# Seven block products instead of eight for thirteen column pairs of the first FFN's input product

## The diff under test

Pairs 5 to 17 of the first FFN now use the seven block products as well. The helpers get the FFN's number `f`; buffers for the token sums of the first FFN lie in memory that is free in that stage; the sum and split operations are those that the second FFN has. In each mixed pair of the first FFN ScalarE scales the two pieces of `w_ada` between its other operations (`ada_piece`), GpSimd's adds stay as they were, and VectorE turns and reduces the accumulator after every second pair (`rows_of`). VectorE and ScalarE also make the four token sums and their splits once, during pairs 1 to 3. Pairs 0 to 4 and 18 to 21 stay plain.

The core of the diff (ScalarE's and VectorE's `mixed_pair` else only get `f`; three more sums of the kind of `sum_3` are left out):

```diff
-MIX_0, MIX_LAST = 5, KF - 1
+MIX_0, MIX_LAST = (5, 5), (17, KF - 1)
...
+LAST_MIX_STEP = MIX_LAST[0] // 2
...
-    return f == 1 and (not is_static(i) or MIX_0 <= 2 * i + jj <= MIX_LAST)
+    return not is_static(i) or MIX_0[f] <= 2 * i + jj <= MIX_LAST[f]
...
+            t4_lo_0 = []
+            for half, (t, name) in enumerate((("full_0", "t1"), ("t_sum_0", "t2"))):
+                sb(f"in_gap{half}", [P, 8, S], stack=s)
+                staged = sb(t, [P, 4, QUAD, S // 2], stack=s)
+                sb(f"in_gap{half + 2}", [P, 1, S], stack=s)
+                t4_lo_0.append(sb(f"t4_lo_in{half}", [P, QUAD // 2, S // 2], f32r, stack=s))
+                t_pair = [sb(f"{name}_in_{e}", [P, QUAD, S // 2], f32r, stack=s) for e in ("hi", "lo")]
+                if half:
+                    t_sum_0, (t2_hi_0, t2_lo_0) = staged, t_pair
+                else:
+                    full_0, (t1_hi_0, t1_lo_0) = staged.rearrange("p a k n -> p (a k n)").rearrange(
+                        "p (k n) -> p k n", k=KD), t_pair
+            sb("ada_gap", [P, ROWS * 8 * P + PIECE], stack=s)
+            t4_hi_0 = [sb(f"t4_hi_in{half}", [P, QUAD // 2, S // 2], f32r, stack=s) for half in range(2)]
+            t3_lo_0 = sb("t3_lo_in", [P, QUAD, S // 2], f32r, stack=s)
...
+        s2 = raw[:, :, KD, :], s2_1
+        s3 = (raw[:, :, KD + 1, :], raw[:, :, KD + 2, :]), (s3_even, acc_rows.rearrange("p (k n) -> p k n", n=P))
...
-                if mixes(int(phase == F2_IN), i, u // 2):
+                f = int(phase == F2_IN)
+                if phase in (F1_IN, F2_IN) and mixes(f, i, u // 2):
                     if u % 2:
                         sp.wait_ge(lo_ready, phase + 4 * i + u)
                     else:
-                        sp.wait_ge(mix_step, stepped(i, u // 2, "s4_lo"))
+                        sp.wait_ge(mix_step, stepped(f, i, u // 2, "s4_lo"))
                 elif phase == F2_OUT and i >= 1 and u == 0:
                     sp.wait_ge(mix_step, out_step(i, "s4_lo"))
...
+            def ada_piece(j, jj, k):
+                ada_scale(ada_raw[:, k], ROWS * (2 * (1 - jj) + k), (ada_in[k], 16 * j))
...
                 if not last:
                     act.wait_ge(unit_done, n + 1)
+                    act.activation(w_hi[:, mix_a[f], low_half, :], raw[:, next_a, low_half, :], ACT.Copy).then_inc(hi_ready, 1)
+                if f == 0:
+                    ada_piece(j, jj, 0)
+                act.wait_ge(mix_ps, product_done(f, i, jj, "p5"))
+                act.wait_ge(g_lo_ready, KF * f + j)
+                snapshot(f, work[:, 1, halves[1]], z)
...
                 if not last:
+                    sum_hi(f, i, jj + 1, "s4")
+                if f == 0:
+                    ada_piece(j, jj, 1)
                 act.wait_ge(unit_done, n + 2)
+                snapshot(f, work[:, 1, halves[0]], x)
+                halves_hi(f, phase, i, jj + 1)
...
-                        if f and is_static(i) and i == 1:
-                            tokens_hi(((0, 2), (1, 3))[jj])
+                        if is_static(i) and i == 1:
+                            tokens_hi(f, ((0, 2), (1, 3))[jj])
...
+            def full_tokens(f):
                 for k in range(0, KD, 2):
-                    dve.tensor_tensor(full[:, k:k + 2, :], u_hi[:, k:k + 2, :].bitcast(f32),
+                    dve.tensor_tensor(full[f][:, k:k + 2, :], u_hi[:, k:k + 2, :].bitcast(f32),
                                       u_lo[:, k:k + 2, :].bitcast(f32), ALU.add).then_inc(t_step, 1)
...
+            def sum_3(f, i, jj):
+                a, b = raw_pair(f, jj)
+                dve.wait_ge(raw_in[((F1_IN, F2_IN)[f] + 2 * jj + 1) % RAW], raw_mix(f, 2 * jj + 1, i))
+                dve.tensor_tensor(s3[f][jj % 2], a[:, top, :], b[:, top, :], ALU.subtract).then_inc(weights_summed, 1)
...
+            def rows_of(i, jj):
+                if jj == 1 and (not is_static(i) or 0 < i < KF // 2 - 1):
+                    ada_rows(i - 1)
+                if jj == 1 and is_static(i) and i == 0:
+                    full_tokens(0)
...
+                            mixed_pair(f, phase, i, jj)
+                            if f == 0:
+                                rows_of(i, jj)
...
-                for i in laps(pe, KF // 2, 3 if f else 1):
+                for i in laps(pe, KF // 2, 3, 1 if f else KF // 2 - LAST_MIX_STEP):
                     for jj in range(2):
                         j = 2 * i + jj
                         if not is_static(j) or f or j >= 2:
                             pe.wait_ge(glu_ready, KF * f + j - 1)
                         if mixes(f, i, jj):
-                            mixed_pair(phase, i, jj)
```

More of the change, by code:

```diff
@@ L138, in mixes, with nth, pairs_mixed @@
 def mixes(f, i, jj):
-    return f == 1 and (not is_static(i) or MIX_0 <= 2 * i + jj <= MIX_LAST)
-def nth(i, jj, steps, name, before):
-    return 2 * len(steps) * i + (len(steps) * (jj - MIX_0) + before + steps.index(name) + 1)
-def counted(i, jj, name, first, steps, last):
+    return not is_static(i) or MIX_0[f] <= 2 * i + jj <= MIX_LAST[f]
+def nth(f, i, jj, steps, name, before):
+    return 2 * len(steps) * i + (len(steps) * (jj - MIX_0[f]) + before + steps.index(name) + 1)
+def pairs_mixed(f):
+    return MIX_LAST[f] - MIX_0[f]
@@ L150, in counted @@
+def counted(f, i, jj, name, first, steps, last, former):
     j = 2 * i + jj if is_static(i) else None
-    if j == MIX_0 and name in first:
-        return first.index(name) + 1
+    before = len(first) + former
+    if j == MIX_0[f] and name in first:
+        return former + first.index(name) + 1
     if name + "+" in steps:
-        return nth(i, jj - 1, steps, name + "+", len(first))
-    return nth(i, jj, steps, name, len(first)) if j != MIX_LAST else \
-        nth(i, jj, steps, steps[0], len(first)) + last.index(name)
@@ L159, in copied @@
[L159 to L171, removed]
+        return nth(f, i, jj - 1, steps, name + "+", before)
+    return nth(f, i, jj, steps, name, before) if j != MIX_LAST[f] else \
+        nth(f, i, jj, steps, steps[0], before) + last.index(name)
+def copied(f, i, jj, name):
+    return counted(f, i, jj, name, FIRST_COPIES, MIX_COPIES, LAST_COPIES,
+                   f * (len(FIRST_COPIES) + len(MIX_COPIES) * pairs_mixed(0) + len(LAST_COPIES)))
@@ L297, in build @@
             sb("g_hi_gap", [P, KF - 10, S], stack=s)
-            full = sb("full", [P, KD, S], stack=s)
+            full_1 = sb("full", [P, KD, S], stack=s)
             sb("g_hi_gap2", [P, 1, S], stack=s)
@@ L367, in build @@
         halves = slice(0, S // 2), slice(S // 2, S)
-        t_hi, t_lo = (t1_hi, t2_hi, t3_hi, (t4_front[0], t4_back_hi)), (t1_lo, t2_lo, t3_lo, (t4_front[1], t4_back_lo))
+        t_hi = (t1_hi_0, t2_hi_0, t3_hi, tuple(t4_hi_0)), (t1_hi, t2_hi, t3_hi, (t4_front[0], t4_back_hi))
+        t_lo = (t1_lo_0, t2_lo_0, t3_lo_0, tuple(t4_lo_0)), (t1_lo, t2_lo, t3_lo, (t4_front[1], t4_back_lo))
+        full, t_sum = (full_0, full_1), (t_sum_0, t_sum_1)
         def pieces(t, n):
@@ L625, in load_late @@
                     .then_inc(ada_in[k], 16)
-            for i in laps(sp, KF // 2):
+            for i in laps(sp, KF // 2, 3, KF // 2 - LAST_MIX_STEP):
                 if is_static(i) and i == 0:
@@ L731, in ada_late @@
                     ins.then_inc(ada_step, 1)
-            for q in range(2 * KF - 2):
-                ada_late(q)
+            for j in range(1, KF):
+                for q in range(2 * j - 2, 2 * j):
+                    ada_late(q)
             for o in range(KD - 1):
@@ L821, in inverse_root, with ada_scale @@
                 act.activation(dst, dst, ACT.Exp, scale=-0.5).then_inc(done, 1)
-            def ada_scale(piece, row, arrived):
+            def ada_scale(piece, row, arrived, ns=range(ROWS)):
                 act.wait_ge(*arrived)
-                for n in range(ROWS):
+                for n in ns:
                     act.activation(piece[:, n], piece[:, n], ACT.Copy, scale=cond[:, row + n:row + n + 1]).then_inc(ada_scaled, 1)
@@ L897, in halves_hi, with sum_hi @@
-            def halves_hi(phase, i, jj):
-                if mixes(1, i, jj) or not is_static(i):
-                    act.wait_ge(sums_done, summed(i, jj, "s1"))
+            def sum_hi(f, i, jj, name):
+                slot, src = {"s2": (mix_a[f], s2[f][:, :, :]), "s4": (mix_b[f], raw_pair(f, jj)[0][:, low_half, :])}[name]
+                act.wait_ge(mix_step, stepped(f, i, jj, name))
+                quad_hi(f, w_hi[:, slot, extra, :], src)
+            def halves_hi(f, phase, i, jj):
+                if mixes(f, i, jj):
+                    act.wait_ge(weights_summed, summed(f, i, jj, "s1"))
@@ L910, in mixed_pair @@
                 j, n = 2 * i + jj, phase + 4 * i + 2 * jj
-                first, last = (is_static(i) and j == e for e in (MIX_0, MIX_LAST))
+                first, last = (is_static(i) and j == e for e in (MIX_0[f], MIX_LAST[f]))
                 x, z = mix_banks(jj)[0], mix_banks(jj)[2]
```

(85 more changed lines are left out.)

247 lines of the change are left out of this document (104 added, 143 removed).

## The computation

```python
D_MODEL, SEQ, D_FF, N_MOD = 1024, 512, 2816, 9

def swiglu(u, w_in, w_out):
    a, b = jnp.split(u @ w_in, 2, axis=-1)        # w_in: 1024 x 5632
    return (jax.nn.silu(a) * b) @ w_out

def reference(x, c, w_ada, b_ada, ...):
    h = x
    cond = jax.nn.silu(c)
    mod = cond @ w_ada[l] + b_ada[l]              # w_ada: 1024 x 9216
    sh1, sc1, gt1, sh2, sc2, gt2, sh3, sc3, gt3 = jnp.split(mod, N_MOD, axis=-1)
    u = modulate(rms_norm(h, g_ffn1[l]), sh1, sc1)
    h = h + 0.5 * gt1 * swiglu(u, w_ffn1_in[l], w_ffn1_out[l])
    u = modulate(rms_norm(h, g_mix[l]), sh2, sc2)
    h = h + gt2 * hybrid_mixer(u, ...)
    u = modulate(rms_norm(h, g_ffn2[l]), sh3, sc3)
    h = h + 0.5 * gt3 * swiglu(u, w_ffn2_in[l], w_ffn2_out[l])
```

## The kernel as it stood

| | us |
|---|---|
| median of 3 runs (lowest, highest) | 1198.35 (1197.55, 1199.88) |
| the profiled execution: its time / its span | 1198.55 / 1196.5 |
| TensorE busy in the span | 1179.9 (99%) |
| VectorE busy in the span | 756.8 (63%) |
| ScalarE busy in the span | 626.8 (52%) |
| GpSimd busy in the span | 201.3 (17%) |

### Profiler output for the unedited kernel

One profiled execution on the slowest core, in us unless ns is written; L12 is line 12 of the kernel. 1 busy time (PEld: TensorE's weight loads), 2 busy tenths in 40 slices (PEclk: granted clock), 3 DMA queues, 4 the chain that ended last, 5 costly groups with the idle time before them and its releaser, 6 DMA issues.

```text
span 1196.5 us, 20179 instructions
## 1 busy us (share of the span) xinstructions
PE 1179.9 (99%) x7503; PEld 993.4 (83%) x7503; DVE 756.8 (63%) x1107; ACT 626.8 (52%) x955; POOL 201.3 (17%) x196
## 2 busy tenths in 40 slices
PE   7999999999999999999999999999999999999998
PEld 5788888888888887777777868888889999998887
DVE  5544444543333794778587566666789999988552
ACT  5555455544444585776873535544446666653331
POOL 1054454453444000000402110003000000000000
PEclk9999999999999999999999999999999999999999
DMA  9777666776654233222233132643233333342440
GB/s 327 224 209 204 197 172 199 210 200 196 168 167 113 59 100 88 71 54 54 70 88 92 54 89 72 211 147 101 71 106 106 105 103 103 102 132 79 114 115 27
DMA packets 235055, 152.53 MB, mean 127 GB/s; under 512 B 8021, under 2 KB 216046, under 8 KB 234990
## 3 DMA queue, kind: packets, MB, share of 16 engines
q1 hardware_dynamic: 230890, 149.62, 43.5%
q10 hardware_dynamic: 4100, 2.02, 0.6%
HBM read 145.31 MB, written 6.29 MB: 127 GB/s over the span
## 4 chain that ended last, share of the span: by engine, by line
PE 93%; ACT 3%; DVE 2%; DMA 1%; issue 1%; SPq 0%; ACTq 0%; DVEq 0%
PE tail L2239 8%; PE tail L2243 7%; PE tail L2248 7%; PE region L2239 7%; PE region L2243 7%; PE region L2248 7%; PE tail L2229 5%; PE tail L2231 5%; PE tail L2230 5%; PE region L2330 5%; PE region L2334 5%; PE region L2327 5%; PE region L2229 2%; PE region L2231 2%; PE region L2230 2%; PE tail L2327 1%
## 5 line engine op out<-in xcount | busy, mean ns | idle before, releaser
L807 ACT ACTIVATE w_hi<-raw 128x1024 fp32r<-128x1024 f32 (+1 forms) x160 | 179.3, 1120 | 289.0 <-PE tail L2248 124.6
L1399 DVE TENSOR_TENSOR w_lo<-raw,w_hi 128x1024 fp32r<-128x1024 f32 (+1 forms) x158 | 220.8, 1397 | 162.3 <-ACT w_hi L807 162.2
L730 POOL TENSOR_TENSOR ada_acc<-ada_raw,ada_acc 128x512 f32<-128x512 f32 x84 | 124.3, 1479 | 99.4 <-ACT ada_raw L827 89.0
L2229 PE MATMUL tail<-u_hi,w_hi 128*128 128x512 f32 x264 | 107.7, 408 | 0.9 <-DVE w_lo L1399 0.9
L2231 PE MATMUL tail<-u_hi,w_lo 128*128 128x512 f32 x264 | 103.0, 390 | 0.0
L2230 PE MATMUL tail<-u_lo,w_hi 128*128 128x512 f32 x264 | 103.0, 390 | 0.0
L2239 PE MATMUL region<-u_hi,w_hi 128*128 128x512 f32 x368 | 91.1, 390 | 0.1
L2243 PE MATMUL region<-u_lo,w_hi 128*128 128x512 f32 x368 | 90.9, 389 | 0.0
L2248 PE MATMUL region<-u_hi,w_lo 128*128 128x512 f32 x368 | 90.9, 389 | 0.0
L2239 PEld LDWEIGHTS region<-u_hi,w_hi 128*128 128x128 f32 x368 | 68.9, 188 | 15.1 <-issue 0.6
L2243 PEld LDWEIGHTS region<-u_lo,w_hi 128*128 128x128 f32 x368 | 69.1, 188 | 14.4
(11 more groups left out here) (493 smaller groups left out, 2355.0 us busy)
## 6 DMA issues: line engine op xcount, KB each, us to landing
raw<-in_w_ffn_in SPq DMA_DIRECT2D x168, 256.0 KB, 3.5
ada_raw<-in_w_ada SPq DMA_DIRECT2D x56, 512.0 KB, 4.1
raw<-in_w_in SPq DMA_DIRECT2D x90, 256.0 KB, 3.3
raw<-in_w_ffn_out SPq DMA_DIRECT2D x32, 384.0 KB, 4.9
raw<-in_w_ffn_out SPq DMA_DIRECT2D x32, 320.0 KB, 4.1
ada_early<-in_w_ada SPq DMA_DIRECT2D x8, 1024.0 KB, 10.6
gates<-kept_gates SPq DMA_DIRECT2D x16, 256.0 KB, 2.9
raw<-in_w_out SPq DMA_DIRECT2D x16, 256.0 KB, 3.2
```

What stands on the lines that cost most here:

```text
L730: ins = pool.tensor_tensor(acc_all, ada_raw[:, slot, n], acc_all, ALU.add)
L807: act.activation(w_hi[:, slot % 2, 0:k, :], raw[:, slot, 0:k, :], ACT.Copy).then_inc(hi_ready, 1)
L1399: dve.tensor_tensor(w_lo[:, slot % 2, 0:k, :], raw[:, slot, 0:k, :], w_hi[:, slot % 2, 0:k, :].bitcast(f32), ALU.subtract).then_inc(lo_rea ...
L2229: pe.matmul(bank(b), wh, xh, start=start and n == 0, stop=False)
```

## Expected

VectorE, full and with GpSimd's adds on top, was taken as the bound: 20.2 + 9.2 - 1.4 - 2.9 = 25.1 us for two pairs, or 28 us, adding 22 to 41 us over thirteen pairs; 1226 us, range 1209 to 1244 us.

## On the chip

New time over old: 1.0461, so slower.

The kernel with the change takes 1254.59 us (median of 4 runs, 1254.05 to 1255.16), the kernel before beside it 1199.12 us (4 runs, 1197.55 to 1201.51): a ratio of 1.0461, 95% interval 1.0441 to 1.048. It is slower by 55.5 us, where the forecast's sum gave 22 to 41 us.

A forecast was written before the change was run, and what follows sets the result against it.

The forecast's parts named there:

- the forecast's sum: Mixed pairs of the first FFN: 12.6 to 14 us a pair, 1.7 to 3.1 us more, 22 to 41 us over thirteen.
- Thirteen pairs would save 10.8 us on TensorE: First FFN, pairs 5 to 17: if TensorE stayed the limit, 10.05 instead of 10.88 us a pair, 13 x 0.83 saved.
- A two-input VectorE operation waits for a GpSimd add that it meets: First FFN: such operations do not run beside adds; seven adds for two pairs, about 1.3 us each, 9.2 us on top.
- the joins: VectorE operations with one operand in PSUM, 2.9 us for two pairs, perhaps able to run beside GpSimd's adds.
- VectorE is the new limit: First FFN, two pairs: 20.2 us VectorE work plus 9.2 of adds, less overlap; 25.1 us, or 28 if joins collide.
- Late adds also hold back loads and ScalarE's scaling: Mixed pairs of the first FFN: late GpSimd adds delay loads and scaling, as only two slots exist; no size given.
- The token sums before pair 5 fit into idle time: First FFN, before pair 5: the added token sums fit into idle time; no cost counted.

The follow-up runs named there:

- the last kernel of the runs: Against the kernel with scaling at the pair's end, scaling and six adds on 64 columns (1220.4 us): turning and reducing moved behind the SwiGLU low part; 1212.4 us.

## Looking back

### Why the prediction was wrong

It had the side right (slower, at a chance of 0.87) and the size wrong: 1226 us with a range of 1209 to 1244 us was forecast, 1254.6 us measured.

**The main cause.** In every pair that is computed with seven block products, TensorE may begin the fifth product only after ScalarE has copied a running sum out of PSUM (the snapshot). The change put the stream of modulation values into both chains that lead to this snapshot, and each of them then takes longer than the four products (5.7 us) that TensorE has to cover it. A round below is two such pairs, in which VectorE turns the accumulator once. One chain is: VectorE turns the accumulator, GpSimd makes the round's first add, the next piece loads (3.78 us), ScalarE scales it, and then comes the snapshot. The other is VectorE's own: turning, reducing, low parts, sums and the low part of the SwiGLU output, with GpSimd's adds in between, each of which holds a two-input operation up by 1.1 us. They lie side by side: with only the first cut (scaling moved to the pair's end) the kernel took 1253.5 us, with only the second relieved (six of seven adds on an eighth of the columns) 1255.0 us, with both 1219.2 us. So 35 of the 55.5 us are shown to come from the two together. In the thirteen pairs TensorE was idle for 46.1 us and busy for 20.6 us more, some 18 us of that by the lower clock (an estimate from the granted clocks); 10.8 us were saved.

The forecast of 1226 us stands for 2.1 us more in each of thirteen pairs, 26.0 us a round. Of the 28.6 us by which it was short, about 17 lie in the six rounds, 28.8 us each, and about 13 in the first of the pairs and the way into it, 15.4 us where 2.1 were counted; 1.3 us come back behind the stage.

Point by point:

- *Thirteen pairs would save 10.8 us on TensorE.* Right as a term: where no wait and no lower clock stood in between, a product took 1.43 us, the 10.05 us a pair of the second FFN.
- *A two-input VectorE operation waits for a GpSimd add that it meets.* Right, and shown for 512 elements also: 0.68 us alone, 1.75 us beside an add. The price was a little high: the sum has 1.3 us for each add, and the operations got longer by 1.1 us (2.34 us instead of 1.23 already in the trace before). That the joins (one operand in PSUM) can run beside an add was left open; one that began inside an add of 1.30 us took its usual 0.41 us (at 179.40 us, with the add at 178.72, in the last kernel of the runs).
- *VectorE is the new limit, and a round of two pairs costs the sum of its work and the adds, 25.1 to 28 us.* This is the step that failed, as a mechanism: a sum of one engine's work. (VectorE's own need was also 9.5 us a pair by the rows, 10.05 less 0.56, and not 9.4, which changes the sum by 0.2 us.) VectorE was not full in the kernel with the change: it was busy for 101.4 of 116 us, standing behind adds included. With six adds nearly taken away it was busy for 83.9 us, and the round did not get shorter (29.1 us). With all adds, and the scaling at the pair's end and on an eighth of the columns, the round became longer (32.0 us), since the adds moved to where the snapshot waits for them. In a kernel with both chains relieved, turning and reducing moved behind the low part of the SwiGLU output, at the same work, gave 8 us. The measured 28.8 us a round are a latency: TensorE's 20.1 us, about 6 us of waiting for the snapshot, and the slow work after it.
- *Late adds also hold back loads and ScalarE's scaling.* Named, but given no price. It was enough by itself for the whole loss of a round: 29.1 us with the adds made short, 28.9 us with the change as made.
- *Nothing for the clock.* This term was missing. Before the change TensorE never stood still here and the granted clock was 1.00; after each of the six idle times of some 5 us it was 0.50 for 3.5 to 6.1 us. With the slow stretches in the first pair that is about 18 us of the stage's 55.9 (an estimate from the mean granted clocks).
- *The token sums before pair 5 fit into idle time.* Wrong. VectorE was busy for 19.5 of the 20 us before 80 us, part of it behind adds, the weight sums of the first of the thirteen pairs came late, and that pair took 24.6 us instead of 10.9. With the scaling moved to the pair's end it took 19.4 us, so 5.3 us belong to the load chain above. The other 8.5 us no run takes apart; that the token sums cause them is read from the traces and not shown.

The account by stages: six rounds at 28.8 us instead of 21.8 are 42.1 us more, the first of the thirteen pairs 13.8 us and the pairs before it 1.6 us, together 57.5 us; behind the stage about 1.3 us of it comes back (the spans, 1252.7 and 1196.5 us, differ by 56.2).

### What to carry to other kernels

When a stage is turned from one limit to a denser schedule, do not only add up each engine's work for a period. Ask what the limiting engine waits for within it, list every chain that ends there, and compare each with the work that covers it; an operation put in an in-order queue ahead of such a handoff brings its own wait for a load along. If removing one suspect changes nothing, remove it together with its rival before acquitting either. And price long waits of TensorE at more than their length: here each us of idle time cost about 0.4 us more at the lower clock (an estimate, 18 over 46.1), while waits of 0.7 to 0.9 us, in the kernel with both chains relieved, left the clock at 1.00.

### What the runs showed of the hardware that was not expected

- An operation of VectorE that meets consecutive adds of GpSimd is let in between two of them, and the two engines alternate: with all adds on 512 columns, and the scaling at the pair's end and on 64, four adds ended at 189.51, 191.74, 193.42 and 195.09 us and four VectorE operations of 0.6 to 1.2 us at 190.59, 192.29, 193.97 and 195.63 us, each of these longer by about 1.1 us. Neither side starved the other there.
- The add on 64 of 512 columns costs GpSimd 0.32 us alone instead of 1.3 us, and VectorE's 0.68 us operations beside it take 0.80 us, 0.12 us more.
- With the scaling at the pair's end and six of seven adds on 64 columns TensorE waited 0.87, 0.71 and again 0.87 us in a round and its granted clock stayed at 1.00. With the scaling cut to 64 columns as well, one wait of 1.84 us in a round was followed by 1.2 GHz: groups of four matmuls 0.85 us apart instead of 0.48, from 186.09 to 189.49 us.
